# Splitting three output-projection weight units inside the attention loop instead of after it

## The chip, the cores and the metric

The kernel runs on one core of one Trainium2 chip. The metric is the device time of one execution in microseconds (us). The time of a kernel is the median of its runs.

## The reference, cut to what matters

Two transformer blocks in f32 over 256 tokens with 1024 features. The change lies in the first block, where sliding-window attention (16 query heads, 2 key/value heads) is followed by its output projection `w_o`.

```python
def sliding_window_sink_attention(h, positions, w_qkv, q_gain, k_gain, sinks, w_o):
    qkv = h @ w_qkv
    ...
    def block_fn(i):
        ...
        p = jax.nn.softmax(jnp.concatenate([s, sink_col], axis=-1), axis=-1)[..., :-1]
        o = jnp.einsum('bkgqs,bskd->bqkgd', p.astype(vb.dtype), vb)
        return o.reshape(B, BLOCK, N_Q_A * HEAD_DIM)

    out = lax.map(block_fn, jnp.arange(S // BLOCK))
    out = jnp.moveaxis(out, 0, 1).reshape(B, S, N_Q_A * HEAD_DIM)
    return out @ w_o

def first_block(...):
    cond = jax.nn.silu(c)
    for i in range(DEPTH):
        mod = (cond @ ada_w[i] + ada_b[i])[:, None, :]
        sh1, sc1, g1, sh2, sc2, g2 = jnp.split(mod, 6, axis=-1)
        h = rmsnorm(x, norm1_g[i]) * (1.0 + sc1) + sh1
        ...
        x = x + g1 * y
        h = rmsnorm(x, norm2_g[i]) * (1.0 + sc2) + sh2
        x = x + g2 * swiglu(h, w_gate[i], w_up[i], w_down[i])
```

## The kernel before

Every large product is made of three TensorE matmuls: the weights are split into a high part `WH` and a low part `WL`, and the activations into `XH` and `XL`. A weight unit (128x2048, f32) lands in one of four slots of `RAW`; ScalarE copies it to `WH` (`high`), VectorE writes `RAW - WH` to `WL` (`low`), and the output projection `wo_a` takes four such units. The attention runs as a loop of eight steps, two heads in each, in which TensorE, ScalarE and VectorE hand each other scores, softmax pieces and the transposed probabilities. Beside its share of the softmax, VectorE sums half a block of `ada_w` in each step (`ada_sum`, four passes over 128x512), and at its end splits the head outputs (`attn_low`). After the loop TensorE first reduces block 9 of these sums (`ada_reduce(9)`) and then multiplies the four units of `wo_a`. Unit 0 of `wo_a` is split ahead of the loop, units 1 to 3 behind it.

Of the kernel before, what the change touches and what calls it, by code (L numbers as in the profile page):

```python
# [58 lines left out]
def starts(counts):  # L59
    at, out = 0, {}  # L60
    for name, n in counts:
        out[name] = at
        at += n
    return out
# [5 lines left out]
U0 = starts(UNITS)  # L70
# [116 lines left out]
def build(nc, a, out):  # L187
    ctx = ExitStack()
    with ctx:
# [180 lines left out]
        def slot(base, k):  # L370
            return (base + k) % 4

        def landed_by(base, k, i):
            return 32 * ((base + k) // 4 + 1) + 32 * i
# [196 lines left out]
        def _(act):  # L571
# [3 lines left out]
            def high(base, k, i=0):  # L575

                s = slot(base, k)
                act.wait_ge(landed[s], landed_by(base, k, i))
                if base + k >= 4:
                    act.wait_ge(w_used, base + k - 3 + 4 * i)  # L580
                act.activation(WH[:, s, :], RAW[:, s, :], ACT.Copy).then_inc(h_ready, 1)  # L581
# [27 lines left out]
            def feed_forward(layer):  # L609
                base, m0, td = U0[f"gu{layer}"], FT * layer, BD[f"gu{layer}"]  # L610

                def gates(i, g):

                    for n in range(2):
                        act.wait_ge(bank_done, i * 2 + td + g + 1)
                        act.activation(TMP[:, 2 * g + n, :], M[:, 4 * g + n, :], ACT.Silu).then_inc(silu_ready, 1)

                def product_highs(i, g):

                    for n in range(2):  # L620
                        act.wait_ge(midf_ready, i * 4 + m0 + 2 * g + n + 1)
                        act.activation(MHF[:, bass.ds((i * 4 + 2 * g + n) * T, T)], TMP[:, 4 + 2 * g + n, :], ACT.Copy).then_inc(midh_ready, 1)  # L622

                high(base, 0)
                high(base, 1)
                norm(2 * layer + 1)
                act.preload_act_table(ACT.Silu)
                high(base, 2)
                high(base, 3)
                with act.Fori(1, 5) as i:  # L630
                    high(base, 0, i)
                    high(base, 1, i)
                    gates(i - 1, 0)
                    product_highs(i - 1, 0)
                    high(base, 2, i)
                    gates(i - 1, 1)
                    high(base, 3, i)
                    product_highs(i - 1, 1)
                high(base, 20)
                high(base, 21)  # L640
                gates(4, 0)
                product_highs(4, 0)
                base = U0[f"dn{layer}"]
                high(base, 0)
                gates(4, 1)
                high(base, 1)
                product_highs(4, 1)
                gates(5, 0)
                product_highs(5, 0)
                with act.Fori(0, 2) as i:  # L650
                    for k in range(2, 6):
                        high(base, k, i)
                high(base, 10)
# [92 lines left out]
            for b in range(8):  # L746
# [8 lines left out]
                    sa_exp(b + 2)  # L755
                act.wait_ge(sa_o, b + 1)
                act.activation(XH[:, b, :], AUX[:, 4, :], ACT.Copy).then_inc(hh_ready, 1)
            for k in range(1, 4):
                high(U0["wo_a"], k)
            feed_forward(0)  # L760


# [158 lines left out]
        def _(dve):  # L921
# [3 lines left out]
            def low(base, k, i=0):  # L925

                s = slot(base, k)
                dve.wait_ge(h_ready, base + k + 1 + 4 * i)
                dve.tensor_tensor(WL[:, s, :], RAW[:, s, :], WH[:, s, :], ALU.subtract).then_inc(l_ready, 1)  # L929

            def ada_sum(b, second, i=0, rows=range(KT)):

                for kt in rows:
                    w = EARLY[b if b < len(EARLY) else 0][:, kt, :]
                    scale = COND[:, KT * second + kt:KT * second + kt + 1]
                    if b < len(EARLY):
                        if kt % 4 == 0:
                            dve.wait_ge(early_landed[b][kt // 4], 16)
                    elif kt % 4 == 0:
                        dve.wait_ge(a_landed[kt // 4], 16 * (b + 1 - len(EARLY)) + 16 * i)  # L940
                    acc = ACC[:, acc_slot(b), :]
                    if kt == 0 and b > FOLDED:
                        dve.wait_ge(acc_turned, b - FOLDED + i)
                    elif kt == 0 and b >= len(EARLY):
                        dve.wait_ge(acc_red, b)
                    elif kt == 0 and b >= 2:
                        dve.wait_ge(acc_red, b - 1)
                    if kt == 0:
                        dve.tensor_scalar(acc, w, scale, None, ALU.mult).then_inc(a_chain, 1)
                    else:  # L950
                        dve.wait_ge(a_chain, 8 * b + kt + 8 * i)
                        dve.scalar_tensor_tensor(out=acc, in0=w, scalar=scale, in1=acc,  # L952
                                                 op0=ALU.mult, op1=ALU.add).then_inc(a_chain, 1)
                    if kt == KT - 1 and b >= FOLDED:
                        ada_part(b, i)
# [10 lines left out]
            def ada_bias(b):  # L966

                dve.wait_ge(acc_red, b + 1)
                at = slice(4 * b, 4 * b + 4)
                dve.tensor_tensor(MOD[:, at], ADP[:, 0:4], VC[:, at], ALU.add).then_inc(mod_ready, 1)  # L970
# [123 lines left out]
            def add_out(stage, layer, g):  # L1094
                last = U0[stage] + (2 + g if stage == "wo_b" else 2 * g + 1)
                for n in range(4):
                    wait_tile(stage, g, n, last)
                    add_tile(layer, 2, 4 * g + n, MODS_BY_OUT[layer])
# [135 lines left out]
            def attn_low(fill, b):  # L1234
                dve.wait_ge(hh_ready, KT * fill + b + 1)
                o = AUX[:, 4, :] if fill == 1 else AUX[:, 0, :]
                high_, low_ = (OH, OL) if fill == 4 and b < 4 else (XH, XL)
                dve.tensor_tensor(low_[:, b, :], o, high_[:, b, :], ALU.subtract).then_inc(xin_ready, 1)
# [6 lines left out]
            for b in range(8):  # L1245
# [8 lines left out]
                half = KT // 2 * (b % 2)  # L1254
                ada_sum(6 + b // 2, 0, rows=range(half, half + KT // 2))
                attn_low(1, b)
            low(U0["wo_a"], 1)
            ada_bias(9)
            low(U0["wo_a"], 2)
            ada_sum(10, 0)  # L1260
            low(U0["wo_a"], 3)
            add_out("wo_a", 0, 0)

            def before_ffn_a():
# [779 lines left out]
```

## Time and profile before

| | before |
|---|---|
| median of 3 runs | 1063.94 us (1062.97 to 1070.12) |
| profiled execution | 1063.94 us, span 1062.2 us |
| TensorE matmul busy | 996.1 us (94%) |
| VectorE busy | 784.0 us (74%) |
| ScalarE busy | 504.8 us (48%) |
| chain that ended last: TensorE, VectorE, ScalarE, DMA | 82%, 9%, 3%, 3% |

The attention loop lies at about 108 to 147 us of the span and the output projection at 148 to 172 us. PE is TensorE's matmul, PEld its weight loads, DVE VectorE and ACT ScalarE. A row of the timeline shows the start of an instruction or of several merged ones, their time and, in brackets, the idle time before them with what ended it. The share of busy time is a mean over the whole span; what bounds a stretch is read in that stretch.

### The profile page before, as it was taken

The numbers are of one execution on the slowest core, as the hardware profiler recorded it, in microseconds if no ns is written. First come the engines' busy times: TensorE is split into PE (matmuls) and PEld (weight loads), VectorE is DVE, ScalarE is ACT, GpSimd is POOL, SyncE is SP. The second block draws the span as 40 slices with busy tenths as digits, with TensorE's granted clock in tenths as the row PEclk, the third lists the DMA queues.
The fourth block names the chain that finished last, engine by engine and source line by source line (L and its number), as shares of the span: only waits on it lengthen the run. The fifth ranks groups of instructions, "written<-read, shape, count | busy, mean of one in ns | idle before, by whom it ended". The sixth has DMA issues, their size and how long they took to land.

```text
span 1062.2 us, 19690 instructions
## 1 busy us (share of the span) xinstructions
PE 996.1 (94%) x7559; PEld 947.2 (89%) x7559; DVE 784.0 (74%) x1108; ACT 504.8 (48%) x773; POOL 32.9 (3%) x48
## 2 busy tenths in 40 slices
PE   2699989999999999999999999999997999999997
PEld 2687678999999988877899999998887989999997
DVE  6885886997779885765599787986955589886432
ACT  3343854444432463544554443245947554443433
POOL 4000000000000000000100000002000100000000
PEclk9597988999999989999899999998998989999998
DMA  9970486799748966443269974888403339964500
GB/s 303 371 284 34 160 269 206 236 360 313 270 167 317 344 228 220 144 174 120 80 216 360 303 271 172 315 311 292 159 1 119 122 125 361 353 227 169 195 33 40
DMA packets 144413, 232.17 MB, mean 219 GB/s; under 512 B 6249, under 2 KB 75409, under 8 KB 144353
## 3 DMA queue, kind: packets, MB, share of 16 engines
q1 hardware_dynamic: 142993, 228.75, 62.0%
q0 software_dynamic: 1072, 2.05, 0.8%
q8 instruction: 41, 0.67, 0.3%
q10 hardware_dynamic: 288, 0.54, 0.2%
q14 instruction: 19, 0.16, 0.0%
HBM read 230.27 MB, written 1.05 MB: 218 GB/s over the span
## 4 chain that ended last, share of the span: by engine, by line
PE 82%; DVE 9%; ACT 3%; DMA 3%; issue 2%; SPq 1%; DVEq 0%; ACTq 0%
PE M L1441 21%; PE M L1443 21%; PE M L1442 21%; DVE ACC L952 3%; PE AUX L1941 3%; DVE WL L929 2%; PE M L1459 2%; PE M L1461 1%; DMA RAW<-in_ada_w 1%; PE M L1465 1%; DMA RAW<-in_wqkv_a 1%; ACT WH L581 1%; PE AUX L1785 1%; PE AUX L1566 1%; PE AUX L1574 1%
## 5 line engine op out<-in xcount | busy, mean ns | idle before, releaser
L1441 PE MATMUL M<-XH,WH 128*128 128x256 f32 x1424 | 408.9, 287 | 4.1 <-DVE XL L1016 2.4
L1442 PE MATMUL M<-XL,WH 128*128 128x256 f32 x1424 | 404.8, 284 | 0.0
L1443 PE MATMUL M<-XH,WL 128*128 128x256 f32 x1424 | 404.6, 284 | 0.0
L929 DVE TENSOR_TENSOR WL<-RAW,WH 128x2048 fp32r<-128x2048 f32 x136 | 309.2, 2289 | 82.6 <-ACT WH L581 82.5
L581 ACT ACTIVATE WH<-RAW 128x2048 fp32r<-128x2048 f32 x136 | 258.2, 1912 | 224.8 <-PE M L1443 145.3
L1441 PEld LDWEIGHTS M<-XH,WH 128*128 128x128 f32 x1424 | 275.3, 193 | 6.4 <-issue 4.4
L1442 PEld LDWEIGHTS M<-XL,WH 128*128 128x128 f32 x1424 | 275.4, 193 | 0.2
L1443 PEld LDWEIGHTS M<-XH,WL 128*128 128x128 f32 x1424 | 275.1, 193 | 0.0
L952 DVE SCALAR_TENSOR_TENSOR ACC<-ADA,COND,ACC 128x512 f32<-128x512 f32 x266 | 199.8, 751 | 9.4
L1441 PE MATMUL M<-MH,WH 128*128 (+1 forms) x528 | 149.1, 282 | 0.6 <-DVE TMP L1031 0.6
L1443 PE MATMUL M<-MH,WL 128*128 (+1 forms) x528 | 148.6, 281 | 0.0
L1442 PE MATMUL M<-ML,WH 128*128 (+1 forms) x528 | 148.6, 281 | 0.0
L1441 PEld LDWEIGHTS M<-MH,WH 128*128 128x128 f32 x528 | 99.4, 188 | 1.1 <-DVE TMP L1031 1.0
L1442 PEld LDWEIGHTS M<-ML,WH 128*128 128x128 f32 x528 | 99.4, 188 | 0.0
L1443 PEld LDWEIGHTS M<-MH,WL 128*128 128x128 f32 x528 | 99.4, 188 | 0.0
L622 ACT ACTIVATE MH<-TMP 128x256 f32 (+1 forms) x66 | 24.4, 413 | 77.9 <-DVE TMP L1031 77.9
L596 ACT ACTIVATE TMP<-X 128x256 f32<-128x256 f32 x56 | 21.6, 415 | 46.3 <-DVE X L989 46.2
L989 DVE SCALAR_TENSOR_TENSOR X<-M,MOD,X 128x256 f32<-128x256 f32 x48 | 20.6, 478 | 24.7 <-PE M L1443 24.7
L1459 PE MATMUL M<-XH,WH 128*128 128x256 f32 x96 | 32.2, 353 | 6.4 <-ACT XH L607 6.4
L549 POOL TENSOR_TENSOR SQS<-TMP 128x256 f32<-128x256 f32 x7 | 5.8, 834 | 997.2 <-ACT TMP L596 997.1
L607 ACT ACTIVATE XH<-TMP,MOD 128x256 fp32r<-128x256 f32 x48 | 23.1, 504 | 26.3 <-DVE TMP L1011 26.3
L1031 DVE TENSOR_TENSOR TMP<-TMP,M 128x256 f32<-128x256 f32 x66 | 24.6, 413 | 11.0 <-PE M L1443 11.0
(246 smaller groups left out, 1129.6 us busy)
## 6 DMA issues: line engine op xcount, KB each, us to landing
ADA<-in_ada_w SPq DMA_DIRECT2D x68, 1024.0 KB, 6.5
RAW<-in_w_gate SPq DMA_DIRECT2D x44, 512.0 KB, 6.3
RAW<-in_w_up SPq DMA_DIRECT2D x44, 512.0 KB, 7.5
RAW<-in_w_down SPq DMA_DIRECT2D x44, 512.0 KB, 5.9
RAW<-in_w_ffn_in SPq DMA_DIRECT2D x44, 512.0 KB, 5.9
RAW<-in_wqkv_b SPq DMA_DIRECT2D x24, 512.0 KB, 6.1
RAW<-in_w_ffn_out SPq DMA_DIRECT2D x22, 512.0 KB, 4.2
RAW<-in_w_in SPq DMA_DIRECT2D x16, 512.0 KB, 7.2
```

Source lines behind the costliest of these rows:

```text
L581: act.activation(WH[:, s, :], RAW[:, s, :], ACT.Copy).then_inc(h_ready, 1)
L596: act.activation(TMP[:, j, :], X[:, j, :], ACT.Square).then_inc(sq_ready, 1)
L607: act.activation(XH[:, j, :], TMP[:, j, :], ACT.Identity, bias=shift).then_inc(hh_ready, 1)
L622: act.activation(MHF[:, bass.ds((i * 4 + 2 * g + n) * T, T)], TMP[:, 4 + 2 * g + n, :], ACT.Copy).then_inc(midh_ready, 1)
L929: dve.tensor_tensor(WL[:, s, :], RAW[:, s, :], WH[:, s, :], ALU.subtract).then_inc(l_ready, 1)
L952: dve.scalar_tensor_tensor(out=acc, in0=w, scalar=scale, in1=acc, op0=ALU.mult, op1=ALU.add).then_inc(a_chain, 1)
L1031: dve.tensor_tensor(TMP[:, 4 + 2 * g + n, :], TMP[:, 2 * g + n, :], M[:, 4 * g + 2 + n, :], ALU.mult).then_inc(midf_ready, 1)
L1441: pe.matmul(out_ap, wh, xh, start=start, stop=False, skip_group_check=True)
L1442: pe.matmul(out_ap, wh, xl, start=False, stop=False, skip_group_check=True)
L1443: return pe.matmul(out_ap, wl, xh, start=False, stop=stop, skip_group_check=True)
L1459: pe.matmul(M[:, tau, :], WH[:, s, cols], xh, start=first and q == 0 and tau % 2 == 0, stop=False, skip_group_check=True)
L1941: pe.matmul(AUX[:, j, :], WSP[:, q, :], rows, start=first and k == 0 and j % 2 == 0, stop=last and k == 1, skip_group_check=True).then_inc ...
```

## The change

Units 1, 2 and 3 of `wo_a` are split at the end of the loop steps 1, 3 and 5, by both engines, and no longer behind the loop. The instructions and their number stay the same.

```diff
@@ ScalarE, in `for b in range(8)` of the attention
                 act.wait_ge(sa_o, b + 1)
                 act.activation(XH[:, b, :], AUX[:, 4, :], ACT.Copy).then_inc(hh_ready, 1)
-            for k in range(1, 4):
-                high(U0["wo_a"], k)
+                if b in (1, 3, 5):
+                    high(U0["wo_a"], (b + 1) // 2)
             feed_forward(0)
@@ VectorE, in `for b in range(8)` of the attention
                 ada_sum(6 + b // 2, 0, rows=range(half, half + KT // 2))
                 attn_low(1, b)
-            low(U0["wo_a"], 1)
+                if b in (1, 3, 5):
+                    low(U0["wo_a"], (b + 1) // 2)
             ada_bias(9)
-            low(U0["wo_a"], 2)
             ada_sum(10, 0)
-            low(U0["wo_a"], 3)
             add_out("wo_a", 0, 0)
```

## Rows read from the trace of the kernel before

**Rows 1.** Timeline: attention steps 3 and 6, and the loop's end

```profile
127.14 0.37 ACT L757 ACTIVATE XH<-AUX 128x256 fp32r<-128x256 f32 x1
128.13 0.42 DVE L1238 TENSOR_TENSOR XL<-AUX,XH 128x256 fp32r<-128x256 f32 x1
...
140.28 0.16 DVE L970 TENSOR_TENSOR MOD<-AUX,VC 128x4 f32<-128x4 f32 x1 [1.34 <-PE AUX L1537]
...
146.78 1.05 PE L1537 MATMUL AUX<-CONST,ACC 128*128 128x1 f32 x8 [1.34 <-DVE ACC L952]
```

**Rows 2.** The page's costliest groups: the two halves of a weight split

```profile
L929 DVE TENSOR_TENSOR WL<-RAW,WH 128x2048 fp32r<-128x2048 f32 x136 | 309.2, 2289 | 82.6 <-ACT WH L581 82.5
L581 ACT ACTIVATE WH<-RAW 128x2048 fp32r<-128x2048 f32 x136 | 258.2, 1912 | 224.8 <-PE M L1443 145.3
```

**Rows 3.** Busy time by stretch: inside the loop, and in the projection

```profile
120.00:130.00 10.00, 9.49 (x65) 6.37 (x64) 9.51 (x26) 9.05 (x33) 0.00 (x0) 1.00 0.65 207
...
150.00:160.00 10.00, 10.00 (x79) 10.00 (x78) 9.61 (x13) 3.18 (x2) 0.00 (x0) 0.91 1.08 368
```

The columns of rows 3 are the stretch and its length in us, the busy time (and instructions) of PE, PEld, DVE, ACT and POOL, then the granted clock, the DMA share and GB/s.

## The prediction

> Inside the attention loop VectorE sets the pace: it is busy 9.51 of 10 us in 120 to 130 us [rows 3]. The loop ends for TensorE when VectorE has finished the sums of block 9; only then does the reduction ahead of the projection start, at 146.78 us [rows 1].
>
> The change puts three low parts of 2.29 us each, 6.9 us, into this VectorE queue [rows 2]. Each also waits for its high part. ScalarE can begin that only when it has written the head output, at 127.51 us in step 3, so it ends near 129.4 us, while VectorE is done with the head output's low part at 128.55 us: about 0.9 us more of waiting, and nearly 1.0 with the hand-over [rows 1, 2]. So each of the first two insertions should cost 3.2 to 3.3 us. The third falls before the 1.34 us in which VectorE waits for TensorE's reduction of block 8 [rows 1], and should cost about 2.0 us. The sum is about 8.5 us on the path.
>
> What is taken away behind the loop was hidden: in 150 to 160 us TensorE is busy for all 10.00 us, while VectorE splits units and sums beside it [rows 3]. The projection did not wait for its weights, so earlier weights give nothing back there. Behind it TensorE still bounds, and I see nothing that takes up the delay.
>
> The strongest way to the other side is that the loop takes up the splits in waits that VectorE has anyway and the freed engines shorten the start of the feed-forward, which would give about 1062 us.
>
> I predict 1072.4 us, with a range of 1068.0 to 1076.0 us. The chances are 0.03 for faster by over 1%, 0.78 for within 1%, and 0.19 for slower by over 1%.

## The result and the profile after

The change made the kernel slower.

| | before | after |
|---|---|---|
| median | 1064.2 us (4 runs, 1062.97 to 1070.12) | 1077.79 us (4 runs, 1077.07 to 1079.16) |
| ratio | | 1.0116, 95% interval 1.0083 to 1.0150 |
| profiled execution | 1063.94 us, span 1062.2 us | 1075.63 us, span 1073.8 us |
| TensorE matmul busy | 996.1 us | 1006.7 us |
| VectorE busy | 784.0 us | 785.3 us |
| ScalarE busy | 504.8 us | 505.1 us |

The ratio stands for 12.3 us of 1064.2, with an interval of 8.8 to 16.0 us; the medians differ by 13.6 us. The profiled execution of the change was its fastest. The work of VectorE and ScalarE is the same; TensorE, with the same 7559 matmuls, was busy 10.6 us longer.

From the page of the kernel after, the two halves of a weight split, which answer to [rows 2]:

```profile
L929 DVE TENSOR_TENSOR WL<-RAW,WH 128x2048 fp32r<-128x2048 f32 x136 | 309.3, 2290 | 84.8 <-ACT WH L581 84.7
L581 ACT ACTIVATE WH<-RAW 128x2048 fp32r<-128x2048 f32 x136 | 258.4, 1912 | 233.5 <-PE M L1442 146.7
```

One split costs what it did. The busy time by stretch of the kernel after, which answers to [rows 3] (stretch and length, then PE, PEld, DVE, ACT, POOL, granted clock, DMA share, GB/s):

```profile
120.00:130.00 10.00, 9.09 (x36) 6.11 (x37) 7.93 (x22) 7.98 (x28) 0.00 (x0) 0.53 0.39 133
150.00:160.00 10.00, 7.62 (x37) 6.55 (x37) 8.10 (x14) 3.04 (x8) 0.00 (x0) 0.50 0.66 214
```

Two things differ. VectorE is no longer busy without a break: 7.93 of 10 us where it was 9.51. And TensorE's granted clock is 0.53 where it was 1.00: for most of the stretch it runs at 1.2 and not at 2.4 GHz, and it is busy for nearly the same time with 36 matmuls in place of 65. In 150 to 160 us the loop is still in progress up to 156 us.

The timeline of VectorE in the kernel after, steps 1 to 3 and the start of step 6, which answers to the VectorE rows of [rows 1]:

```profile
116.28 0.42 DVE L1238 TENSOR_TENSOR XL<-AUX,XH 128x256 fp32r<-128x256 f32 x1
117.45 2.29 DVE L929 TENSOR_TENSOR WL<-RAW,WH 128x2048 fp32r<-128x2048 f32 x1 [0.76 <-ACT WH L581]
...
124.29 0.42 DVE L1238 TENSOR_TENSOR XL<-AUX,XH 128x256 fp32r<-128x256 f32 x1
...
126.64 1.02 DVE L1203 TENSOR_REDUCE SM<-M 128x2 f32<-128x256 f32 x2 [1.65 <-PE M L1729]
...
131.20 0.42 DVE L1238 TENSOR_TENSOR XL<-AUX,XH 128x256 fp32r<-128x256 f32 x1
132.37 2.29 DVE L929 TENSOR_TENSOR WL<-RAW,WH 128x2048 fp32r<-128x2048 f32 x1 [0.75 <-ACT WH L581]
...
149.79 0.13 DVE L970 TENSOR_TENSOR MOD<-AUX,VC 128x4 f32<-128x4 f32 x1
```

In the kernel before, the `XL` rows on both sides of the one in [rows 1], 128.13 us, are these:

```profile
122.96 0.42 DVE L1238 TENSOR_TENSOR XL<-AUX,XH 128x256 fp32r<-128x256 f32 x1
133.08 0.42 DVE L1238 TENSOR_TENSOR XL<-AUX,XH 128x256 fp32r<-128x256 f32 x1
```

The `XL` rows mark the ends of the steps. Step 2 contains the low part (2.29 us) and the wait for the high part (0.76 us). Step 3 contains no split, and yet a wait of 1.65 us for TensorE's scores (`M`, L1729) stands in it; the same row comes again in step 5, at 141.56 us. The kernel before has no such wait from step 2 on. The wait of 1.34 us for the reduction of block 8 [rows 1] is gone: the bias at 149.79 us starts at once.

TensorE's timeline in the kernel after shows where the scores lost their time, and what answers to the last of [rows 1]:

```profile
116.41 1.05 PE L1536 MATMUL AUX<-CONST,ACC 128*128 128x1 f32 x8 [0.69 <-DVE ACC L952]
117.94 0.40 PE L1750 MATMUL AUX<-PT,VA 128*64 128x128 f32 x2 [0.47 <-ACT PT L751]
...
120.91 1.59 PE L1739 MATMUL AUX<-CONST,PR 128*128 128x128 f32 x6 [1.81 <-ACT PR L740]
122.43 0.79 PE L1727 MATMUL M<-KS,QA 64*128 64x128 f32 x2
123.02 1.06 PE L1728 MATMUL M<-KS,QA 64*128 64x256 f32 x2
...
156.08 1.86 PE L1536 MATMUL AUX<-CONST,ACC 128*128 128x1 f32 x8 [0.99 <-DVE ACC L952]
```

While VectorE splits, TensorE stands idle for 1.81 us, since ScalarE cannot divide the next probabilities. After that the six transposes take 1.59 us; the same six took 0.88 us in the kernel before:

```profile
120.20 0.88 PE L1740 MATMUL AUX<-CONST,PR 128*128 128x128 f32 x6
```

The reduction behind the loop takes 1.86 us and not 1.05, and the projection starts slow as well.

These 1.81 us are not what first brought the clock down. The busy time by stretch around their start (same columns as above) shows the fall a little after 119.0 us, when the idle time had just begun:

```profile
118.50:119.00 0.50, 0.50 (x9) 0.36 (x5) 0.50 (x1) 0.00 (x0) 0.00 (x0) 1.00 0.94 365
119.00:119.50 0.50, 0.10 (x1) 0.00 (x0) 0.50 (x1) 0.00 (x0) 0.00 (x0) 0.65 1.04 406
119.50:120.00 0.50, 0.00 (x0) 0.00 (x0) 0.47 (x4) 0.00 (x0) 0.00 (x0) 0.50 1.02 397
```

What came before it are the two shorter idle times of 0.69 and 0.47 us, on both sides of a reduction (`AUX<-CONST,ACC`). The first stands in the kernel before too. The second does not: in it TensorE waits for the transposed probabilities (`PT`), which ScalarE copies only behind its high part:

```profile
115.50 1.92 ACT L581 ACTIVATE WH<-RAW 128x2048 fp32r<-128x2048 f32 x1
```

Step by step, from the start of one step's `XL` row to the next (the column "clock held" is an experiment below, the change with filler matmuls, in its profiled execution):

| us | before | after | change, clock held |
|---|---|---|---|
| step 1 to 2 (first split) | 4.95 | 8.01 | 8.01 |
| step 2 to 3 | 5.17 | 6.91 | 5.16 |
| step 3 to 4 (second split) | 4.95 | 8.01 | 8.06 |
| step 4 to 5 | 5.16 | 6.91 | 5.16 |
| step 5 to 6 (third split) | 4.89 | 6.47 | 6.53 |
| step 6 to the end of step 7's row | 3.93 | 3.77 | 4.28 |
| loop from step 1 | 29.05 | 40.08 | 37.20 |
| from there to the last addition of the projection | 26.33 | 28.15 | 24.32 |

From the last addition to the end of the span the two kernels take 888.8 and 889.3 us. The loop grew by 11.03 us and the projection by 1.82. This execution had reached step 1 by 1.73 us earlier, so the spans differ by 11.03 + 1.82 + 0.48 - 1.73 = 11.6 us.

### The profile page after: what moved, and what is told of

The parts are those of the page before. It is cut to its first block, busy times and chain, and to the rows that moved or that the text cites. A ratio compares the mean times of both kernels' runs of the same rounds, so it can differ in the third digit from the quotient of the medians.

```text
span 1073.8 us, 19690 instructions
## 1 busy us (share of the span) xinstructions
PE 1006.7 (94%) x7559; PEld 955.1 (89%) x7559; DVE 785.3 (73%) x1108; ACT 505.1 (47%) x773; POOL 32.5 (3%) x48
## 3 DMA queue, kind: packets, MB, share of 16 engines
HBM read 230.27 MB, written 1.05 MB: 215 GB/s over the span
## 4 chain that ended last, share of the span: by engine, by line
PE 83%; DVE 8%; ACT 4%; issue 3%; DMA 1%; SPq 0%; DVEq 0%; ACTq 0%
PE M L1440 21%; PE M L1442 21%; PE M L1441 21%; DVE ACC L952 3%; PE AUX L1940 3%; DVE WL L929 2%; PE M L1458 2%; PE M L1460 2%; DMA RAW<-in_ada_w 1%; PE M L1464 1%; ACT WH L581 1%; PE AUX L1784 1%; PE AUX L1565 1%; PE M L1728 1%; PE M L1727 1%
```

## The experiments

Theory 1: the cost is VectorE's longer queue, and on top of it TensorE's granted clock, which falls while TensorE is kept waiting. Rivals: the scores are late only because the hand-over is late; ScalarE's queue, with three times 1.9 us more, is what costs; the place of the low part in the step is what matters. Beside the first four kernels below the kernel before took 1064.95 us, with a range of 1062.55 to 1078.12 in 25 runs, so the medians are read together with the loop lengths in the profiles.

### Filler matmuls behind the odd steps

```diff
@@ the change, TensorE
+            pe.wait_ge(h_ready, U0["wo_a"] + 1)
             for b in range(8):
...
                 sa_rows(b)
+                if b in (1, 3, 5):
+                    for _ in range(14):
+                        pe.matmul(AUX[:, 7, :], WH[:, 1, 0:P], WH[:, 1, 0:T], start=True, stop=True, skip_group_check=True)
```

> The change, with 14 matmuls of 128x256 whose result nobody reads added on TensorE behind the head outputs of steps 1, 3 and 5, where TensorE idles 1.81 us in the changed kernel. Theory 1: of the 13.6 us, about 5 to 6 us come because TensorE, left idle while VectorE splits, has its granted clock fall to 0.50, so that the scores come 1.65 us late to VectorE in steps 3 and 5 and the reduction and the projection start slow. Then the clock stays higher between 120 and 155 us, those waits of VectorE shrink to under 0.5 us, and the time is 1071 to 1074 us. Rival: the scores come late because the softmax hand-over itself is late, whatever the clock; then the time stays at 1077 to 1079 us.

Measured: 1073.99 us, ratio 1.0058 (1.0015 to 1.0101), the time of theory 1. The profiled execution was the slowest of ten, 1078.21 us; its clock was at 0.50 until about 121.7 us, and its loop took 37.22 us. VectorE's timeline in it around step 3:

```profile
130.21 0.42 DVE L1238 TENSOR_TENSOR XL<-AUX,XH 128x256 fp32r<-128x256 f32 x1
135.37 0.42 DVE L1238 TENSOR_TENSOR XL<-AUX,XH 128x256 fp32r<-128x256 f32 x1
136.60 2.29 DVE L929 TENSOR_TENSOR WL<-RAW,WH 128x2048 fp32r<-128x2048 f32 x1 [0.81 <-ACT WH L581]
```

and the busy time by stretch there:

```profile
125.00:130.00 5.00, 5.00 (x37) 3.64 (x37) 4.76 (x13) 4.01 (x15) 0.00 (x0) 1.00 0.37 144
130.00:135.00 5.00, 4.63 (x38) 3.85 (x37) 4.75 (x13) 4.63 (x17) 0.00 (x0) 1.00 0.64 210
```

With the clock at 1.00 step 2 to 3 takes 5.16 us, as in the kernel before, and not 6.91. But the filler stood one step ahead of the gap, and in 140 to 150 us of this execution the clock was at 0.72 and 0.60 again. So the rival of the late hand-over was weakened here, not ruled out.

### The low parts at another place

```diff
@@ the change, VectorE
                 if b % 2 == 0 and b > 0:
                     ada_bias(5 + b // 2)
+                if b in (2, 4, 6):
+                    low(U0["wo_a"], b // 2)
                 half = KT // 2 * (b % 2)
                 ada_sum(6 + b // 2, 0, rows=range(half, half + KT // 2))
                 attn_low(1, b)
-                if b in (1, 3, 5):
-                    low(U0["wo_a"], (b + 1) // 2)
```

> The change, with each of the three low parts moved on VectorE from the end of step 1, 3, 5 to the middle of step 2, 4, 6, behind the division and the maxima that ScalarE and TensorE wait for and just ahead of the sums. The VectorE work in the loop is the same 6.9 us, the wait of 0.76 us for the high part should go, and the softmax chain is no longer held up. Theory 1 (VectorE's queue sets the pace, and the hold idles TensorE): about 1071 us, the 6.9 us alone, with TensorE's clock near 1.0 through most of the loop. Rival that the hold of the softmax alone costs the time and VectorE has room for the work: 1064 to 1067 us. Rival that the place does not matter: 1077 us.

Measured: 1078.57 us (four runs, 1074.19 to 1080.27), ratio 1.0101 (1.0009 to 1.0193), 7.6 us above what was expected: the rival that the place does not matter met the time. The interval is wide, but no run came down to the expected 1071 us. What VectorE waited for between 105 and 165 us (total, times, longest):

```profile
DVE SM L1203 <- PE M L1729: 4.4, 4, 2.2
DVE MOD L970 <- PE AUX L1536: 3.0, 2, 1.6
```

The wait for the high part is gone, as expected. But the granted clock lies at 0.61, 0.50 and 0.50 in the three stretches of 5 us from 120 us, and the scores are up to 2.2 us late. The loop took 38.39 us. So the clock fell, at about 121.1 us, though no low part held up the softmax; ahead of the fall stands the same wait of TensorE for ScalarE's copy of `PT`, 0.48 us.

### The low parts cut to 8 columns

```diff
@@ the change, VectorE
                 if b in (1, 3, 5):
-                    low(U0["wo_a"], (b + 1) // 2)
+                    k = (b + 1) // 2
+                    s = slot(U0["wo_a"], k)
+                    dve.wait_ge(h_ready, U0["wo_a"] + k + 1)
+                    dve.tensor_tensor(WL[:, s, 0:8], RAW[:, s, 0:8], WH[:, s, 0:8], ALU.subtract).then_inc(l_ready, 1)
```

> The change, with the three low parts in the loop cut from 2048 to 8 columns, the waits kept; the rest of the low part of units 1 to 3 of the projection's weights is left out, so WL keeps older contents there. Theory 1: what stays is the wait of 0.76 us for the high part and about 0.1 us of work, three times, 2.5 us, too short a hold to bring TensorE's clock down: 1066 to 1068 us. Rival that the high parts on ScalarE carry most of the cost: 1072 us or more.

Measured: 1072.15 us, ratio 1.0046 (1.0009 to 1.0083): the time of the rival, and 4 us above theory 1. VectorE's waits between 105 and 165 us:

```profile
DVE SM L1203 <- PE M L1732: 8.4, 5, 3.9
DVE WL L1261 <- ACT WH L581: 2.3, 3, 0.8
```

Of theory 1 its size for this case fell: without the work of the low parts (0.17 us each) the clock still went to 0.50 (from 125 to 155 us), and the scores alone kept VectorE for 8.4 us, against 1.7 us between 105 and 165 us in the kernel before. The loop took 38.06 us, and the time is only 5.6 us under that of the change: what VectorE no longer does is in part replaced by its wait for a slow TensorE.

### The high parts alone

```diff
@@ the change, VectorE (the order of the kernel before)
-                if b in (1, 3, 5):
-                    low(U0["wo_a"], (b + 1) // 2)
+            low(U0["wo_a"], 1)
             ada_bias(9)
+            low(U0["wo_a"], 2)
             ada_sum(10, 0)
+            low(U0["wo_a"], 3)
             add_out("wo_a", 0, 0)
```

> ScalarE's half of the change alone: the high parts at the ends of steps 1, 3 and 5, the low parts behind the loop as before. Theory 1: VectorE waits for nothing new, ScalarE's copies of the probabilities come up to 1.9 us later three times, of which VectorE's queue hides most: 1064 to 1067 us. Rival that ScalarE, 9.05 of 10 us busy in the loop before, is as binding as VectorE: 1069 to 1071 us.

Measured: 1070.41 us, ratio 1.0023 (0.9984 to 1.0061); the medians differ by 5.5 us, as the rival of ScalarE's queue had it, but the interval of the ratio includes 1. VectorE's waits between 115 and 150 us, and the busy time of the loop:

```profile
DVE SM L1203 <- PE M L1730: 8.2, 3, 3.9
DVE XL L1238 <- ACT XH L757: 0.6, 1, 0.6
```

```profile
115.00:145.00 30.00, 29.00 (x135) 19.88 (x131) 20.24 (x52) 23.14 (x69) 0.00 (x0) 0.62 0.54 175
```

The profiled execution says how: VectorE waited for ScalarE's own result for 0.6 us, and for scores 8.2 us. TensorE was busy 29 of 30 us at a mean clock of 0.62. Its loop took 38.13 us against 29.05. The profiled execution was the slowest of ten (1074.96 us), so it shows the mechanism and not the typical size. Left open: does the 5.5 us come from ScalarE's queue, or from the clock?

### The same filler in three kernels

The last three kernels have matmuls in the gaps themselves: in the kernel before (control) and the kernel with the high parts alone, eight in each of steps 2, 4 and 6; in the change, 14 more behind the head outputs of these steps.

```diff
@@ TensorE, in all three; the last two lines only in the change
+            def spin(n, to):
+                for _ in range(n):
+                    pe.matmul(AUX[:, to, :], WH[:, 1, 0:P], WH[:, 1, 0:T], start=True, stop=True, skip_group_check=True)
+
+            pe.wait_ge(h_ready, U0["wo_a"] + 1)
             for b in range(8):
                 sa_turn(b)
                 if b + 2 < 8:
                     sa_scores(b + 2)
                 if b % 2 == 0 and b > 0:
+                    pe.wait_ge(mod_ready, 5 + b // 2)
+                    spin(4, 7)
                     ada_reduce(5 + b // 2)
+                    pe.wait_ge(xin_ready, KT + b)
+                    spin(4, 5)
                 sa_rows(b)
+                if b % 2 == 0 and b > 0:
+                    spin(14, 0)
```

> The kernel before, with 8 matmuls of 128x256 whose result nobody reads added on TensorE in steps 2, 4 and 6, four ahead of the reduction and four ahead of the head outputs. It is the control for the other two runs of this call. In the loop of the kernel before TensorE is at a granted clock of 1.0 from 115 to 135 us and VectorE sets the pace, so 1 us of matmuls per pair of steps should cost little: 1064 to 1067 us.

> ScalarE's half of the change alone (high parts in the loop, low parts behind it), with the same 8 matmuls in steps 2, 4 and 6 as the control, in the two gaps of about half a microsecond that TensorE had there. Without them this kernel took 1070.4 us, and its profile shows the clock at 0.50 from 125 to 145 us and VectorE waiting 2.08, 2.20 and 3.90 us for scores. Theory 1, that the late copies of ScalarE only cost because the clock falls: the clock stays near 1.0 and the time is within 2 us of the control. Rival, that ScalarE's own queue (three times 1.9 us) is what costs: it stays 5 to 6 us above the control.

> The change, with the same 8 matmuls in steps 2, 4 and 6, and 14 more behind the head outputs of these steps, where TensorE idles 1.81 us while VectorE splits. Theory 1: with the clock near 1.0 in the loop, VectorE waits for no scores there and the loop grows only by VectorE's queue, about 3.05 us in steps 2 and 4 and 1.6 us in step 6; the time is 7 to 9 us above the control, and 4 to 6 us under the change as it is. Rival, that the late scores come from the late hand-over and not from the clock: 12 to 14 us above the control.

| | median | ratio to before (1064.34 us) | loop in its profile |
|---|---|---|---|
| control, with filler | 1067.98 us | 1.0018 (0.9990 to 1.0047) | 32.59 us |
| high parts alone, with filler | 1067.38 us | 1.0020 (0.9982 to 1.0058) | 30.18 us |
| change, with filler | 1071.45 us | 1.0060 (1.0033 to 1.0088) | 37.20 us |

The first two cannot be told from the kernel before by their intervals. The control's median came out above its expectation. Its profiled execution had the clock at 0.50 ahead of the filler's first place, as the busy time by stretch of the control shows:

```profile
110.00:115.00 5.00, 5.00 (x23) 3.42 (x21) 4.68 (x13) 3.55 (x14) 0.00 (x0) 0.50 0.00 0
115.00:120.00 5.00, 5.00 (x23) 3.63 (x23) 2.61 (x7) 2.61 (x9) 0.00 (x0) 0.50 0.67 215
120.00:125.00 5.00, 5.00 (x30) 3.70 (x29) 4.09 (x13) 3.74 (x13) 0.00 (x0) 0.89 0.40 105
```

So its loop of 32.59 us does not price the filler. The high parts alone with filler, busy time of the loop and VectorE's waits between 115 and 150 us:

```profile
115.00:145.00 30.00, 26.61 (x183) 19.54 (x181) 26.44 (x64) 27.77 (x80) 0.00 (x0) 0.94 0.60 194
```

```profile
DVE XL L1238 <- ACT XH L757: 1.2, 2, 0.6
DVE ACC L952 <- DMA ADA<-in_ada_w: 0.6, 1, 0.6
DVE MOD L970 <- PE AUX L1537: 0.5, 1, 0.5
```

In this execution, the third fastest of twelve, the same ScalarE work in the same places costs the loop 1.1 us, and not 9.1 as in the slowest of ten without filler: the clock is 0.94, and not one wait for scores is left. Between these two profiles ScalarE's queue costs about 1.2 us, two waits of 0.6, and the rest was the clock. The medians show it less sharply: 5.5 us over the kernel before without the filler, 3.0 with it, which is 0.6 us under the control.

The change with filler, in the fastest of its twelve executions: busy time of the loop, VectorE's only wait between 115 and 150 us, and the `XL` rows of steps 2 and 3:

```profile
115.00:145.00 30.00, 26.46 (x181) 19.94 (x180) 26.62 (x56) 25.20 (x73) 0.00 (x0) 0.97 0.48 150
```

```profile
DVE WL L929 <- ACT WH L581: 2.4, 3, 0.8
```

```profile
124.40 0.42 DVE L1238 TENSOR_TENSOR XL<-AUX,XH 128x256 fp32r<-128x256 f32 x1
129.56 0.42 DVE L1238 TENSOR_TENSOR XL<-AUX,XH 128x256 fp32r<-128x256 f32 x1
```

The hand-over from VectorE is as late as in the change itself, and the waits for scores are gone, 3.3 us of them. That rules out the rival of the late hand-over. Of what is left of the loop's growth, 37.20 - 29.05 = 8.15 us, 7.8 us lie in the three steps with a split and are VectorE's queue; 0.35 us lie in the last step, where VectorE waited 0.43 us for a head output. The time is 6.3 us under that of the change, with no overlap of their runs (1068.90 to 1074.93 against 1077.07 to 1079.16), and 7.1 us over the kernel before. It is 4.1 us over the high parts alone with filler. Against the control it is only 3.5 us and not the 7 to 9 expected, since the control itself lost 3.6 us to the filler or its clock. Which of the two wasn't separated. Nor were the 14 matmuls behind the head outputs tried without the 8 ahead of them.

## Why the prediction was wrong

The main cause of the slowdown is the low part of a weight unit, 2.29 us of VectorE's work, that VectorE, which sets the pace of the attention loop, got in three of its steps, with a wait of about 0.76 us each time for the high part that ScalarE writes first. In the profile of the change these three steps grew by 3.06, 3.06 and 1.58 us, 7.7 us in all. The second cause is TensorE's clock, about 5 us: two steps without a split grew by 1.74 and 1.75 us, and the output projection behind the loop by 1.8 us, while the granted clock was 0.50 to 0.78 in every stretch of 5 us between 120 and 165 us; the loop's last step was 0.2 us shorter. Together this is 12.9 us, and the times differ by 12.3 us (8.8 to 16.0).

Matmuls added to the change in TensorE's gaps, whose result nobody reads, tell the two apart. In a profile of that kernel the clock was 0.97 between 115 and 145 us and not 0.63, the two steps without a split took 5.16 us each, as in the kernel before, and those with a split took as long as in the change, within 0.1 us. The loop took 37.20 us, against 40.08 in the change and 29.05 before, and the median was 1071.45 us.

The two costs don't simply add up over kernels. With the low parts cut to 8 columns the kernel still took 1072.15 us, and with the high parts alone in the loop 1070.41 us: the clock fell to 0.50 in both, and between 115 and 150 us VectorE waited 7.1 and 8.2 us for TensorE's scores, where it waited for none in the kernel before. With the added matmuls in both, the change was 4.1 us slower than the high parts alone by the medians, and its profiled loop 7.0 us longer.

- VectorE's queue: the prediction put 3.2 to 3.3 us on each of the first two insertions, 2.0 us on the third, and 8.5 us on the sum. The three steps grew by 7.7 us. This step was right in mechanism, and 10% large: the wait for the high part was 0.76 us and not 0.9 to 1.0, and the third cost 1.58 us.
- In the kernel before, VectorE waits 1.34 us in step 6 for TensorE's reduction of one block of sums; this was to hide a part of the third split. It did: the wait is gone from the profile after.
- What was taken away behind the loop was to give nothing back. The projection's stretch got no shorter in the change, but 1.8 us longer. With the added matmuls it took 24.32 us and not 26.33 as before. By estimate the clock makes up for about 1.7 of these 2.0 us, since it stood at 0.84 and 0.82 in the two stretches of 5 us from 145 to 155 us of the kernel before, 0.16 and 0.18 of 5 us under full rate; so at most a few tenths came from the earlier weights.
- The step that failed is the one from VectorE's queue to the time. The prediction put it that "The sum is about 8.5 us on the path". TensorE's clock is no term of that sum; the row that the prediction read for VectorE's busy share, at 120 to 130 us, has a granted clock of 1.00, and in the change it is 0.53 there. At the lower clock six transposes take 1.59 us and not 0.88, the scores reach VectorE 1.65 us late in each of the two steps that hold no split, and the reduction behind the loop takes 1.86 us and not 1.05. With these 5 us the time lies 1.8 us above the upper end of the range, 1076.0 us, at 1077.79 us.
- The chance given to a slowdown of over 1% was 0.19, since the sum of 8.5 us lay under that bound; the clock carried it over.

The trace of the kernel before already had rows at the half clock. TensorE's reduction in step 6 came after an idle time of 2.47 us and ran at the half clock, 1.86 us:

```profile
138.38 1.86 PE L1537 MATMUL AUX<-CONST,ACC 128*128 128x1 f32 x8 [2.47 <-DVE ACC L952]
```

What brought the clock down in the change stays open in part. TensorE does idle for 1.81 us while VectorE splits, but in the profile the clock fell just after 119.0 us, when this idle time had hardly begun. Ahead of the fall TensorE waited 0.47 us for a copy of probabilities that ScalarE makes only behind its high part, a wait that the kernel before does not have. The same wait of 0.47 or 0.48 us stands ahead of the first fall in the profiles with the high parts alone, with the low parts cut to 8 columns and with the low parts moved to the middle of the next step, at about 121.9, 122.6 and 121.1 us; in the kernel before the clock stayed at 1.00 from 111 to about 138 us. So it is likely that ScalarE's half of the change starts the loss of the clock; no run separates this wait from the rest.

The Trainium skill, in "TensorE: Matmul & The Clock Gate", section "What's actually happening", says that TensorE's array is at half rate by default and that activity releases the throttle. The traces agree: with the change's own instructions and the same late hand-over, added matmuls in the gaps took the mean clock of 115 to 145 us from 0.63 to 0.97 and VectorE's waits for scores from 3.3 us to none. The same page of the Trainium skill, section "Loop structure matters more than you think", puts it that the loop nest decides whether the matmuls stay at full rate. Here it was what other engines do between TensorE's turns: with the high parts moved alone, VectorE's direct wait for ScalarE was 0.6 us, and the loop grew by 9.1 us in the profiled execution, the slowest of ten, with the clock at 0.62.

## What to carry to other kernels

Before work is moved into a loop of short hand-overs, sum up the queue of the engine that sets the pace, and then ask which other engine is made to wait by the new work; if it is TensorE, price its share of the loop at the half clock too, from rows of the same trace at that level. Work that is hidden behind a long run of matmuls is best left there: the three splits cost nothing that the profile shows behind the loop, and 7.7 us in it, before any effect of the clock. To tell a late hand-over from a slow clock, fill the gap with matmuls that nobody reads and look whether the wait goes.

## What the runs showed of the hardware

The clock can stay at 0.50 while TensorE is busy: in the profile with the high parts alone it was busy for all 5 us of each stretch from 125 to 145 us, and each of them had a clock of 0.50. The last thing TensorE did at full clock there was a head output, after idle gaps of 0.53 and 0.47 us around a reduction with one column per matmul; the next transposes took 1.54 us. From the rise of the clock at about 111.6 us to this fall at about 121.9 us TensorE had no longer gap than these, and a busy engine was no sign of the full clock.

Executions of one and the same kernel differ too: 25 runs of the kernel before lay between 1062.55 and 1078.12 us, the three fastest at a mean clock of 0.962 or 0.947 and the three slowest at 0.932 or 0.931. Between them the mean clock does not order the times, as 1063.39 us came at 0.947 and 1065.74 us at 0.959. Nor does it show the loss in one stretch: the profiled executions of the kernel before and of the change have 0.947 and 0.948. Why a given execution loses the clock was not settled.
